# Copying the values of a head pair out of PSUM on VectorE instead of ScalarE, with the convolution's taps divided anew

## The edit

The copy of the values (560 columns and 16 more) goes from ScalarE to VectorE, behind the third piece of taps shown in a pass and the turn of the cached keys. The pieces of `CONV` from tap 21 on are cut otherwise: before the mix there are now three taps (21 to 23) that stood behind it, behind it four (24 to 27), after the first softplus sum one (28), and after the sums' low parts two (29, 30).

```
-                def values_kept(src):
-                    act.wait_ge(tile_done, tile(i, T_V) + 1)
-                    nc.scalar.activation(cols2(vT[:, 0:TOK], HALF), src[:, :, 0:HALF], ACT.Copy)
-                    nc.scalar.activation(vT[:, TOK:TOK + META], src[:, 0, 0:META], ACT.Copy).then_inc(v_kept, 1)
-
                 if first:
-                    values_kept(z[:, 0:2])
                     act.wait_ge(cw_turned, 1)
...
                 high_ahead(5)
-                if not first:
-                    values_kept(dense[:, 0])
...
-            CONV = [range(a, b) for a, b in ((0, 8), (8, 11), (11, 12), (12, 21), (21, 25), (25, 27), (27, TAPS))]
+            CONV = [range(a, b) for a, b in ((0, 8), (8, 11), (11, 12), (12, 21), (21, 24), (24, 28), (28, 29), (29, TAPS))]
...
+                def keep_keys(t, src, dst, kept):
+                    dve.wait_ge(tile_done, tile(i, t) + 1)
+                    nc.vector.tensor_copy(cols2(dst[:, 0:TOK], HALF), src[:, :, 0:HALF])
+                    nc.vector.tensor_copy(dst[:, TOK:TOK + META], src[:, 0, 0:META]).then_inc(kept, 1)
...
                 conv_before(3)
+                keep_keys(T_V, z[:, 0:2] if first else dense[:, 0], vT, v_kept)
+                conv_before(4)
                 if not first:
                     gate_mix(prev)
-                conv_before(4)
+                conv_before(5)
                 for n in range(3):
                     softplus_sum(2 * i, n, 0)
                     if n == 0:
-                        conv_before(5)
+                        conv_before(6)
                 tile_sums(2 * i, 0)
...
                 sums_low(2 * i)
-                conv_before(6)
+                conv_before(7)
```

## The computation

```
p = rmsnorm(x) @ w_in                # GLU a | GLU b | q | k | v | gate_conv | gate_attn
glu = a * sigmoid(b)
conv = depthwise(glu, width 31); A = silu(layernorm(conv)) @ w_pw2
z = q.k / 8 ;  log_1m = log_sigmoid(-z) below the diagonal
a = exp(log_sigmoid(z) + reverse cumulative sum of log_1m behind the key)
B = a @ v
m = sigmoid(gate_conv) * A + sigmoid(gate_attn) * B ;  x += m @ w_out
x += relu(rmsnorm(x) @ w_up)^2 @ w_down ;  y = rmsnorm(x)
```

## Baseline

| | |
|---|---|
| profiled execution | 954.1 us, span 952.3 us |
| TensorE busy | 941.3 us (99%), granted clock 0.999 |
| VectorE busy | 535.3 us (56%) |
| ScalarE busy | 528.7 us (56%) |
| chain that ended last | PE 97% |
| w_lo<-w_raw, 512 KB, from issue to landing | 5.0 us (median) |

### One profiled run, no edit

The page is one execution under the profiler, slowest core; times in us unless marked ns, Lnnn a source line. Parts: engine busy times, 40 slices in busy tenths (PEclk is TensorE's granted clock), DMA queues, the critical chain, the costliest instruction groups (busy, mean ns, idle before and its releaser), DMA issues.

```text
span 952.3 us, 19721 instructions
## 1 busy us (share of the span) xinstructions
PE 941.3 (99%) x7473; PEld 923.1 (97%) x7473; DVE 535.3 (56%) x915; ACT 528.7 (56%) x826; POOL 257.3 (27%) x188
## 2 busy tenths in 40 slices
PE   8999999999999999999999999999999999999997
PEld 8899999999999999999999999999999999999997
DVE  6479999999999999997653322222111122221133
ACT  6788787878787878786733343333111133331153
POOL 5301010101010101012243444445334244454340
PEclk9999999999999999999999999999999999999999
DMA  6776667676758585768132223234233133243102
GB/s 181 151 175 132 171 125 176 121 180 116 185 109 184 109 181 113 158 144 211 46 110 80 80 85 101 85 93 120 89 88 89 47 88 88 88 121 98 45 23 95
DMA packets 189520, 111.37 MB, mean 117 GB/s; under 512 B 35437, under 2 KB 181277, under 8 KB 189482
## 3 DMA queue, kind: packets, MB, share of 16 engines
q1 hardware_dynamic: 176666, 80.28, 30.6%
q0 software_dynamic: 7632, 27.79, 15.9%
q10 hardware_dynamic: 5184, 2.78, 1.0%
HBM read 75.97 MB, written 7.06 MB: 87 GB/s over the span
## 4 chain that ended last, share of the span: by engine, by line
PE 97%; ACT 1%; DMA 1%; issue 1%; DVE 0%; POOL 0%; DVEq 0%; POOLq 0%
PE dense L551 83%; PE z L671 3%; PE dense L846 3%; PE z L635 2%; PE z L705 2%; DMA w_lo<-w_raw 1%; PE z L565 1%; PE z L639 1%; PE dense L715 0%; PE z L838 0%; PE z L629 0%; PE dense L578 0%; PE z L691 0%; PE z L710 0%; PE z L621 0%
## 5 line engine op out<-in xcount | busy, mean ns | idle before, releaser
L534 POOL TENSOR_TENSOR w_lo<-w_raw,w_hi 128x1024 fp32r<-128x1024 f32 x80 | 192.3, 2406 | 295.0 <-ACT w_hi L939 295.0
L551 PE MATMUL dense<-r_hi,w_hi 128*128 128x272 f32 (+1 forms) x1264 | 263.5, 291 | 1.2 <-DMA w_lo<-w_raw 0.6
L551 PE MATMUL dense<-r_lo,w_hi 128*128 128x272 f32 (+1 forms) x1264 | 262.6, 289 | 0.0
L551 PE MATMUL dense<-r_hi,w_lo 128*128 128x272 f32 (+1 forms) x1264 | 262.2, 289 | 0.0
L939 ACT ACTIVATE w_hi<-w_raw 128x1024 fp32r<-128x1024 f32 x134 | 140.9, 1054 | 113.6 <-PE dense L551 102.6
L551 PEld LDWEIGHTS dense<-r_hi,w_hi 128*128 128x128 f32 x1264 | 198.2, 188 | 1.6 <-DMA w_lo<-w_raw 0.8
L551 PEld LDWEIGHTS dense<-r_lo,w_hi 128*128 128x128 f32 x1264 | 198.8, 188 | 0.7 <-DVE r_lo L1355 0.6
L551 PEld LDWEIGHTS dense<-r_hi,w_lo 128*128 128x128 f32 x1264 | 199.1, 188 | 0.0
L1374 DVE SCALAR_TENSOR_TENSOR acc<-conv_in,cw_cur,acc 128x574 f32<-128x574 f32 x232 | 172.8, 811 | 0.5
L511 POOL DMA_DIRECT2D w_lo<-w_raw x53 | 45.2, 853 | 362.4 <-ACT w_lo L941 362.4
L551 PE MATMUL dense<-s_hi,w_hi 128*128 128x272 f32 x640 | 132.3, 288 | 0.0
(11 more groups left out here) (258 smaller groups left out, 1289.6 us busy)
## 6 DMA issues: line engine op xcount, KB each, us to landing
w_raw<-in_w_in_dram SPq DMA_DIRECT2D x54, 512.0 KB, 5.5
w_lo<-w_raw POOLq DMA_DIRECT2D x53, 512.0 KB, 5.0
w_raw<-in_w_up_dram SPq DMA_DIRECT2D x32, 512.0 KB, 4.0
w_raw<-in_w_down_dram SPq DMA_DIRECT2D x32, 512.0 KB, 3.5
w_raw<-in_w_pw_dram SPq DMA_DIRECT2D x8, 512.0 KB, 3.6
w_raw<-in_w_out_dram SPq DMA_DIRECT2D x8, 512.0 KB, 3.6
x_tok<-in_x_prompt_dram SPq DMA_DIRECT2D x4, 512.0 KB, 6.1
out_dram<-k_blk SPq DMA_DIRECT2D x32, 64.0 KB, 2.4
```

The source lines that it names most:

```text
L534: pool.tensor_tensor(w_lo[:, n], w_raw[:, n], w_hi[:, n].bitcast(F32), ALU.subtract).then_inc(lo_post, 1)
L551: mm = nc.tensor.matmul(out[:, h, 0:half], w[:, wslot, k, :], m[:, k, c0 + h * half:c0 + (h + 1) * half], start=(k == 0 and n == 0), stop= ...
```

## On the chip

The kernel now needs 1.1% more time.

The changed kernel takes 965.08 us (median of 4 runs, 964.13 to 965.98) against 954.13: a ratio of 1.0113, 95% interval 1.0101 to 1.0127, so slower by about 1%. Its profiled execution took 963.88 us with a span of 962.1 us, 9.8 us over the span before.

A forecast was written before the change was run, and what follows sets the result against it. TensorE was taken to bound the kernel, busy 941.3 of 952.3 us, so only its waits count. 954.2 + 11.2 (seven late passes) - 1.0 (first pass's gain) = 964.4 us, range 960.5 to 966.5.

The forecast's parts named there:

- the largest term: In each of seven repeated passes, copy and three taps before the mix make TensorE's masks 1.6 us late: 11.2 us.
- The first pass: Scores there wait 1.82 us for ScalarE's copy; with the change they could start near 37.7 instead of 39.24, 1.5 us sooner.
- the next weight addition: In the first pass, issued from 35.15 to 36.15, it lands 5.0 us later, near 41, taking back some gain.
- the 1.0 that was counted: The first pass's gain in us, after the next weight addition takes back some of the 1.5 us.
- The way to the other side: Two taps fewer behind the softplus sums bring q_low forward 1.46 us, leaving 0.1 us wait a pass: 953.9 us; faster 0.06.

## Review

### Why the prediction was right, and the step of it that failed

**The cause, and the largest term.** The mix is VectorE's small step that takes the sample part of the product of probabilities and values out of a bank, and TensorE's masks overwrite that bank, so TensorE waits for the mix. Forecast was that the copy and three taps, put ahead of the mix, make this a new wait in each of seven repeated passes. That is the main cause of the 1.1% by which the kernel is slower: in the changed kernel TensorE waits seven times for the mix, 9.8 us in all, and a pass takes 50.05 us instead of 48.54. The new division of the taps alone, with the copy left on ScalarE, cost 0.79 us a pass (960.38 us in all). The copy alone, with the taps divided as before, cost none: 953.14 us, less than the 954.91 of the kernel before on the same chip. VectorE works off its instructions in order, and between the end of the nine taps that stand ahead of the mix (12 to 20) and the last moment for the mix there were 1.4 us to spare. The copy's 0.73 us fits, three taps (2.18) don't, and both together exceed it by 1.5.

**Its size.** 1.6 us a pass was forecast, 11.2 in all; measured were 1.5, some 10.5 in all. The excess of 0.1 has its source in reading: the end of the nine taps was taken as start plus busy time (6.59 us), though the next instruction starts 6.51 us after the first, since VectorE's instructions overlap a little at their ends; and the copy was put at 0.76 us by a transpose of like width, where by starts it is 0.73. For that copy the Trainium skill, VectorE: DVE Perf Modes, section "The TRN2 errata", has 120 cycles and one per element at 0.96 GHz from PSUM; an estimate by that page for 560 columns is 0.71 us, and the trace's 0.73 to 0.74 us for the large piece agrees nearly.

**The first pass.** In this pass the scores waited 1.82 us for ScalarE's copy of the values; that moving the copy to VectorE gains there was right. The stretch from the turns of the taps to the turn of the values went from 4.54 us to 3.00, 1.54 us less. The step that failed is what takes part of the gain back. Forecast was the next weight addition, landing near 41 us; but the unit that needs it began at 39.91, right behind the turn of the values, without a wait. Its issue in the changed kernel:

```profile
34.86 0.99 POOL L511 DMA_DIRECT2D w_lo<-w_raw  x1 [4.84 <-ACT w_lo L941]
```

The time to landing that the profile gives counts from the start of this instruction, and here it is 4.9 us: the addition landed at 39.76. The forecast had added 5.0 us to the end of the issue (36.15 in the kernel before) instead of its start (35.15). What took 0.7 of the 1.54 us back was the mix once more. VectorE didn't come forward by as much as TensorE: its nine taps of the first repeated pass begin 43.47 us after the turns of the taps, and 44.23 before, 0.76 us sooner where TensorE gained 1.54:

```profile
79.89 6.59 DVE L1365 SCALAR_TENSOR_TENSOR acc<-conv_in,cw_cur,acc 128x574 f32<-128x574 f32 x9
```

These start at 79.89 with the turns at 36.42, those of the kernel before at 80.95 with the turns at 36.72.

The first of the seven waits is therefore 2.0 us and not 1.3. With the first pass's copy put back on ScalarE all seven are 1.3. The net gain, 0.8 us, is near the 1.0 that was counted, by another road: that term came out by luck.

**The way to the other side.** Two taps fewer behind the softplus sums might have brought q_low forward and closed the wait. They didn't: q_low, VectorE's first step for the next pair of heads, stands 0.22 us for ScalarE's q_twice in the changed kernel as before. And ScalarE's last wait ahead of q_twice is one of 2.24 us for a unit of TensorE. So the start of VectorE's chain moves with TensorE, and the lateness comes anew in each pass.

**What is left over.** Seven late passes, the part of the gain given back and the gain make 10.5 + 0.7 - 1.54 = 9.7 us. The profiled executions' spans differ by 9.8 and the medians by 10.95, where the forecast had 10.2. The profiled execution of the changed kernel (963.88 us) is the shortest of its 15; those at a granted clock of 0.996 or 0.997 took 965.44 to 966.17 us, those at 0.998 963.88 to 965.00. So the last 1.2 us goes with the clock, but where it is lost in those executions no trace shows. No term of the forecast stood for it.

### What to carry to other kernels

An engine that runs its instructions in order has a room ahead of each one that another engine waits for: the time from the end of the work before it to the moment that the waiter needs it. Here work put there was free within that room of 1.4 us (0.73 us cost nothing) and cost its full excess in every pass beyond it (0.79 us a pass for 2.18, 1.5 for 2.91), although VectorE was busy 45.97 of 48.50 us of the loop to begin with; so measure the room between the starts of two instructions, and put fillers such as taps behind the awaited write. The Trainium skill, Perfetto Trace Analysis, section "Optimization Strategy", advises to find the gaps of the engine that counts and what updates the semaphore that it waits on; here that reading led straight to the mix.

### What the runs showed of the hardware

The wait of the first pass can cost TensorE its clock. In the profiled execution with the new division of the taps alone, the windows around that wait (us; busy us and instructions of the engines; granted clock; DMA share; GB/s):

```profile
36.00:38.00 2.00, 1.19 (x13) 0.89 (x11) 0.00 (x0) 1.98 (x3) 0.00 (x0) 1.00 0.90 166
38.00:40.00 2.00, 1.03 (x8) 1.03 (x8) 0.00 (x0) 1.98 (x5) 0.86 (x1) 0.71 0.90 149
40.00:42.00 2.00, 2.00 (x8) 1.81 (x8) 0.00 (x0) 1.88 (x4) 0.43 (x1) 0.50 1.00 178
42.00:44.00 2.00, 2.00 (x17) 2.00 (x17) 0.00 (x0) 2.00 (x5) 0.41 (x1) 0.94 0.98 164
```

After the short turns of the taps and a wait of 1.79 us the granted clock fell to 0.50, which is 1.2 GHz of 2.4; the score matmul of 512 columns took 0.77 us there and 0.48 in the changed kernel, and the stretch from the turns of the taps to the turn of the values 6.02 us (36.48 to 42.50) instead of 4.54. The kernel before had the same wait in its profiled execution (1.82 us) and kept 1.00 throughout it, and so did the changed kernel with the first pass's copy back on ScalarE (1.81 us): the clock fell in one of three traces. The Trainium skill, TensorE: Matmul & The Clock Gate, section "What's actually happening", has a gate with just these two levels that follows how busy the engine has lately been; the rows agree as to the levels (1.00 and 0.50; 0.71 and 0.94 are windows in which it changed). So the copy on VectorE in the first pass may also take away an occasion for the fall: with it alone the nine executions were listed at 0.997 to 0.999 and lay within 0.9 us, while the kernel before, on the same chip, spread over 3.2 us, its longest execution (956.91 us) at 0.994. That the spread comes from this one wait is not shown: those executions left no trace, and the changed kernel, whose first pass has no such wait, spreads over 2.3 us too.
